# A turn with four rows on TensorE, three modulation rows moved, and a first query by halves of k

## The chip, the cores and the metric

The kernel runs on one core of one Trainium2 chip. The metric is the device time of the whole program in microseconds (us). Before the change it is 1743.99 us (median of 3 runs, 1739.26 to 1747.48). Nothing is split over cores, and all values are fp32.

## What is computed

The reference chains two transformer blocks over 256 tokens of width 1024. Shortened to its core:

```python
# first block
mod = silu(c) @ w_ada + b_ada                    # 1024 x 6144; shift1, scale1, gate1, shift2, scale2, gate2
h = rms_norm(x, norm1_w) * (1 + scale1) + shift1
q, k, v, cb, cc, cx, iq, ik, iw = split(h @ w_in)
x = x + gate1 * (mix(attention_of_the_64_best(q, k, v, iq, ik, iw), conv(cb, cc, cx)) @ w_out)
h2 = rms_norm(x, norm2_w) * (1 + scale2) + shift2
x = x + gate2 * peer_ffn(h2)                     # per token 8 heads x 16 experts:
#   a = gelu(peer_u[expert] . h2);  out = sum(g * a * peer_v[expert])
# second block; a context of 256 further tokens goes through the same weights
mod_x, mod_c = silu(c_2) @ w_ada_2 + b, silu(c_ctx) @ w_ada_2 + b   # 1024 x 9216, nine vectors each
x   = x   + 0.5 * g1x * swiglu(modulate(rmsnorm(x),   sh1x, sc1x), w13_ffn1, w2_ffn1)
ctx = ctx + 0.5 * g1c * swiglu(modulate(rmsnorm(ctx), sh1c, sc1c), w13_ffn1, w2_ffn1)
q, k, v, g, f, ga, gf = split(modulate(rmsnorm(x), sh2x, sc2x) @ w_in_2)     # kc, vc the same of ctx
x = x + g2x * ((sigmoid(ga) * retention(q, k, v, kc, vc, g) + sigmoid(gf) * fourier(f)) @ w_out_2)
x = x + 0.5 * g3x * swiglu(modulate(rmsnorm(x), sh3x, sc3x), w13_ffn2, w2_ffn2)
return rmsnorm(x, norm_final)
```

## The kernel before

The program is a hand-written order on each engine with semaphores between them. PE is TensorE, DVE VectorE, ACT ScalarE, POOL GpSimd, SP the engine that starts the weight loads.

**Weights.** They are read in slabs of 128 x 4096 words (2 MB; `w2_ffn` 1.4 MB) into a ring in SBUF of four slots (three from the context on). `slab_order` lists them in the order in which TensorE uses them, `slots_of` gives each a slot, and SP goes through the list in order: for each slab it waits until the slab that lay in the slot is released, then starts the load (L1209). So a slab that waits for its slot also holds up all that stand behind it on SP. Most slabs are split before use into an upper part rounded to fp32r (ACT, L1325) and the rest (POOL L1244 in the first block, DVE L1837 otherwise), in four pieces, and are multiplied in three fp32r products.

**Modulation rows.** `MODS` numbers 30 slabs of `w_ada` and `w_ada_2`, each giving 512 columns of the modulation. A "row" is eight matmuls of 32 x 512 on TensorE (`row_of`); two to four rows share a PSUM bank (`ROW_GROUPS`), are copied out by ACT and turned into columns by four small matmuls (`mod_turn`). The first four rows (0 to 3) give shift1 and scale1 and stand first of all; rows 22 to 24 give the gate g2x and are used near the end. Before, rows 22 and 23 have buffers of their own (`gap_slab`), row 24 lies in the ring:

```python
IN_ROWS, GATE_ROWS = {0: 23, 10: 24}, (25, 26, 27)
```

that is, row 22 stands after the norm of the turn, row 23 after hidden block 0 and row 24 after hidden block 10 of the feed-forward; their turn (`OUT_TURNS`) stands in the second half of the feed-forward.

**Start.** Rows 0 to 3, one turn, then the first norm's result times scale plus shift, block k by block (eight blocks of 128 features): DVE scales (L1919), ACT makes the upper part (L1359), DVE the rest (L1925). The index query `iq` (two groups, four weight pieces, 96 matmuls of 256 columns) is the first product, then the index key `ik`.

**Experts.** 256 rows (128 a token tile) are gathered by POOL from HBM, 1 MB each. DVE takes the dot products (L2324) in batches of two rows. For tile 0 TensorE adds the weighted rows with a diagonal matrix from ACT (`add_row`), for tile 1 DVE adds them (`sum_batch`, L2335). Beside this TensorE does the context's feed-forward, keys (`kc`) and values (`vc`).

**The turn** (from tile 1's last rows to the feed-forward of tile 1, tag `f1`): DVE adds all but the last two rows and sets `experts`; TensorE transposes this sum into PSUM (`expert_turn`), adds the last two rows, DVE adds the result to x (L2238), ACT squares, TensorE sums the squares, ACT and DVE make the norm, TensorE starts hidden block 0. SP's list at this place (`tail_at` is the first slab of `f1`):

```python
sp.dma_start(gap_slab[j], dram["w_ada_2"][MODS[GAP + j][1]])  # j = 0, 1, right behind slab tail_at
sp.wait_ge(sem("experts_added"), 1)                           # then four loads of late constants
```

The late constants are 1.8 MB (decay masks, DFT, rope) and are used from the second half of `f1` on. `f1` has eleven hidden blocks with a `w13_ffn1` slab each and eight output blocks with a `w2_ffn1` slab each. Then follow the projections of the second block (gf, f, ga, query rq, key rk, value rv, rg), the retention and the last feed-forward.

## Time and profile before

| what | value |
|---|---|
| median of the runs | 1743.99 us (1739.26 to 1747.48) |
| the profiled execution | 1742.14 us, its span 1740.2 us |
| busy: PE, PE weight loads, DVE, ACT, POOL | 1633.1, 1463.8, 1172.2, 662.5, 412.1 us |
| mean granted clock of TensorE | 0.973 |
| HBM over the span | 310 GB/s; 403 to 424 GB/s in most of the expert stage |

The profiled execution lies 1.85 us under the median. Busy TensorE time is a modelled length, so gaps and what ended them tell more than the share. The stages on the trace's time axis: start and first block to 241 us, experts to 1024 us, the turn to 1039 us, `f1` to 1152 us, projections to 1429 us, retention and output to 1537 us, last feed-forward to 1733 us.

### The profile page before, as it was taken

How to read it: one execution, taken by the hardware profiler on the slowest of the kernel's cores; microseconds unless marked ns; L12 is line 12 of the kernel's file. 1: busy time of each engine (PE TensorE's matmuls, PEld its weight loads, DVE VectorE, ACT ScalarE, POOL GpSimd, SP SyncE). 2: the span in 40 equal slices, each digit the busy share in tenths (PEclk: the TensorE clock that was granted, in tenths of full speed). 3: DMA queues.
4: the chain of work that ended last, by engine and by line, in shares of the span. 5: the costliest groups of instructions: out<-in, count | busy, mean ns of one | idle time of the engine just before them, and what ended most of it. 6: DMA issues, size and time to landing. Idle time of an engine off the chain costs nothing.

```text
span 1740.2 us, 28793 instructions
## 1 busy us (share of the span) xinstructions
PE 1633.1 (94%) x11530; PEld 1463.8 (84%) x11530; DVE 1172.2 (67%) x1985; ACT 662.5 (38%) x1265; POOL 412.1 (24%) x327
## 2 busy tenths in 40 slices
PE   5999889996899899999999989989999999999997
PEld 3978679996898899998898547879988986989997
DVE  3565458985998596788888687655556447665554
ACT  3434323332433353333112137544334432354443
POOL 0563424442444543434443310000000000000000
PEclk7999999998999999999999999989999999999999
DMA  9568699999999999999999999865474430445442
GB/s 387 227 264 368 248 424 418 405 403 422 408 409 420 417 364 423 422 420 418 420 413 421 420 386 362 322 230 194 157 302 177 188 145 24 176 189 194 179 167 91
DMA packets 58162, 540.58 MB, mean 311 GB/s; under 512 B 6448, under 2 KB 6576, under 8 KB 7728
## 3 DMA queue, kind: packets, MB, share of 16 engines
q1 hardware_dynamic: 21024, 269.27, 39.2%
q0 software_dynamic: 37008, 269.50, 37.7%
q8 instruction: 91, 1.49, 0.3%
q14 instruction: 39, 0.32, 0.0%
HBM read 537.70 MB, written 1.05 MB: 310 GB/s over the span
## 4 chain that ended last, share of the span: by engine, by line
PE 54%; DMA 23%; DVE 13%; issue 7%; ACT 2%; POOL 1%; SPq 0%; POOLq 0%; DVEq 0%; ACTq 0%
PE psum L485 54%; DMA arena<-in_experts,idx_stage 17%; DVE arena L2335 4%; DMA ring<-in_w_ada 2%; DMA ring<-in_w_ffn 2%; DVE arena L2324 2%; DMA ring<-in_w_in 1%; POOL arena L1272 1%; DVE ring_r L1837 1%; DMA ring<-in_w_out 1%; ACT ring_r L1325 0%; DVE arena_r L1903 0%; DVE small L2324 0%; DVE arena L2443 0%; DVE x_t L2238 0%
## 5 line engine op out<-in xcount | busy, mean ns | idle before, releaser
L2324 DVE CUSTOM_DVE_ANT_0 arena<-arena 128x1024 f32<-128x1024 f32 x256 | 313.6, 1225 | 142.7 <-DMA arena<-in_experts,idx_stage 135.6
L1837 DVE TENSOR_TENSOR ring_r<-ring,ring_r 128x1024 fp32r<-128x1024 f32 (+1 forms) x216 | 258.6, 1214 | 213.5 <-ACT ring_r L1325 212.3
L1272 POOL DMA_INDIRECT arena<-in_experts,idx_stage x256 | 303.4, 1185 | 356.8 <-DVE arena L2335 152.1
L1325 ACT ACTIVATE ring_r<-ring 128x1024 fp32r<-128x1024 f32 (+1 forms) x216 | 222.8, 1047 | 194.6 <-PE psum L485 136.3
L485 PE MATMUL psum<-small_r,ring_r 128*128 128x256 f32 x1600 | 289.1, 284 | 5.9 <-DVE h_t_r L1925 4.1
L485 PE MATMUL psum<-small,arena 128*128 128x128 f32 x2080 | 252.4, 283 | 30.2 <-ACT small L1699 29.4
L485 PEld LDWEIGHTS psum<-small,arena 128*128 128x128 f32 x2080 | 247.6, 199 | 34.3 <-ACT small L1699 27.6
L485 PEld LDWEIGHTS psum<-small_r,ring_r 128*128 128x128 f32 x1600 | 246.8, 190 | 11.3 <-issue 10.8
L485 PE MATMUL psum<-h_t,ring 128*128 128x256 f32 (+1 forms) x1360 | 247.4, 340 | 2.1 <-ACT h_t L1581 2.1
L485 PEld LDWEIGHTS psum<-h_t,ring 128*128 128x128 f32 x1360 | 218.7, 191 | 24.8 <-issue 3.8
L485 PE MATMUL psum<-arena_r,ring_r 128*128 128x256 f32 x1552 | 227.2, 281 | 2.8 <-DVE arena_r L1903 2.8
L485 PE MATMUL psum<-h_t_r,ring_r 128*128 128x256 f32 x800 | 224.3, 280 | 0.0
L485 PEld LDWEIGHTS psum<-arena_r,ring_r 128*128 128x128 f32 x1552 | 202.7, 189 | 3.2 <-DVE arena_r L1903 3.2
L1755 ACT ACTIVATE small<-small 128x2 f32<-128x2 f32 x127 | 25.8, 203 | 457.5 <-DVE small L2324 457.4
L2335 DVE SCALAR_TENSOR_TENSOR arena<-arena,small 128x1024 f32<-128x1024 f32 x125 | 160.6, 1285 | 4.7 <-ACT small L1692 0.3
L485 PEld LDWEIGHTS psum<-h_t_r,ring_r 128*128 128x128 f32 x800 | 152.2, 190 | 0.1
L485 PEld LDWEIGHTS psum<-ring 128*128 128x128 f32 x1056 | 121.9, 194 | 4.3 <-DVE ring L2271 2.9
L485 PE MATMUL psum<-ring 128*128 128x128 f32 x1056 | 122.3, 277 | 3.0 <-DVE ring L2271 2.8
L485 PE MATMUL psum<-arena,ring 128*128 128x256 f32 (+1 forms) x704 | 118.7, 330 | 0.0
L485 PEld LDWEIGHTS psum<-arena,ring 128*128 128x128 f32 x704 | 107.3, 193 | 9.4
L1244 POOL TENSOR_TENSOR ring_r<-ring,upper 128x1024 fp32r<-128x1024 f32 x34 | 86.5, 2566 | 118.6 <-ACT upper L1325 76.4
L485 PE MATMUL psum<-arena_r,upper 128*128 128x256 f32 x512 | 96.6, 291 | 11.3 <-DVE arena_r L1925 5.6
(263 smaller groups left out, 1701.0 us busy)
## 6 DMA issues: line engine op xcount, KB each, us to landing
ring<-in_w_ffn SPq DMA_DIRECT2D x34, 2048.0 KB
ring<-in_w_in SPq DMA_DIRECT2D x31, 2048.0 KB, 11.1
ring<-in_w_ada SPq DMA_DIRECT2D x25, 2048.0 KB, 10.9
ring<-in_w_ffn SPq DMA_DIRECT2D x24, 1408.0 KB
arena<-in_w_ada SPq DMA_DIRECT2D x5, 2048.0 KB, 13.2
ring<-in_w_out SPq DMA_DIRECT2D x4, 2048.0 KB
ring<-in_peer_wq SPq DMA_DIRECT2D x4, 2048.0 KB, 18.2
ring<-in_p_ret SPq DMA_DIRECT2D x4, 2048.0 KB
```

Source lines behind the costliest of these rows:

```text
L485: return nc.tensor.matmul(o, a, b, start=first, stop=last)
L1244: nc.gpsimd.tensor_tensor(whole(i, ring_r), whole(i, ring), upper(i).bitcast(F32), ALU.subtract).then_inc(lo_made, 1)
L1272: nc.gpsimd.indirect_dma_start(rows[slot % GBUF], None, dram["experts"], bass.IndirectOffsetOnAxis(ap=idx_stage[:, slot:slot + 1], axis=0) ...
L1325: nc.scalar.activation(upper(i), whole(i, ring), ACT.Copy).then_inc(hi_made, 1)
L1755: nc.scalar.activation(acts[:, n % 8, :], dots[:, n % 8, :], ACT.Gelu_apprx_tanh).then_inc(sem("gelus"), 1)
L1837: nc.vector.tensor_tensor(whole(i, ring_r), whole(i, ring), upper(i).bitcast(F32), ALU.subtract).then_inc(lo_made, 1)
L2324: step(nc.vector.tensor_tensor_reduce(u, u, h2[:, n // PER_TILE, :], 1.0, 0.0, ALU.mult, ALU.add, dots[:, n % 8, s:s + 1]), sem("dots"))
L2335: ins = STT(y_sum, row, weight, y_sum, ALU.mult, ALU.add)
```

## The change

* The first four rows are taken in the order 0, 2, 1, 3 in two groups. Rows 0 and 2 give shift and scale of the blocks k = 0 to 3, rows 1 and 3 those of k = 4 to 7. The `iq` slab is loaded third. `iq` is done by halves of k in two held PSUM banks: group 0 and group 1 over the first half, with row 1 and row 3 in between, then both over the second half. DVE makes the rests of the first four pieces (before: two, POOL the others). `ROW_GROUPS`, `FIRST_SLOTS` and `LATER_SLOTS` follow from this.
* `PE_BATCHES = 2`: TensorE adds four rows at the turn instead of two, DVE two less.
* The last context value group (`vc7`) moves from the expert stage into the turn: half of it before the sum of squares, half behind it. Its slab is released behind the second half. Its bank is that of `yt1_0`, the first half of the experts' sum. ACT takes the square root's table before the squares and splits the first pieces in another order.
* Rows 22, 23 and 24 leave the turn and `f1` (`gap_slab` is gone). Their slabs are in the ring, row 22 in the middle of rk, row 23 between rk and rv, row 24 in the middle of rv; their turn stands behind the first group of rg. The late constants are loaded behind the third slab of `f1`. The waits for them move behind the hidden blocks.

The diff, cut:

```diff
-IN_ROWS, GATE_ROWS = {0: 23, 10: 24}, (25, 26, 27)
-ROW_GROUPS = [(0, 1, 2, 3), (4, 5, 6, 7), (8, 9), (10, 11), (12, 13, 14, 15), (16, 17, 18), (19, 20, 21),
+GATE_ROWS, KEY_ROWS, ROW_HOME = (25, 26, 27), (22, 23, 24), {22: 1, 25: 1, 28: 0, 29: 1}
+LATE_AFTER = 2
+PE_BATCHES = 2
+ROW_GROUPS = [(0, 2), (1, 3), (4, 5, 6, 7), (8, 9), (10, 11), (12, 13, 14, 15), (16, 17, 18), (19, 20, 21),
               (22, 23, 24), (25, 26, 27), (28,), (29,)]
-IN_TURNS, OUT_TURNS = {}, {1: 7}
+FIRST_SLOTS, LATER_SLOTS = (0, 1, 2, 3, 0, 1), (3, 0, 2, 1)
-CTX_FIRST, CTX_SECOND = QUERY + 5 + 4 * (ALONE + AHEAD), 122 - 4 * (ALONE + AHEAD)
+CTX_FIRST, CTX_SECOND = QUERY + 5 + 4 * (ALONE + AHEAD), 120 - 4 * (ALONE + AHEAD)
...
-    first = (mods[:4] + w_in(0) + [("w_idx", 0, KD * 136)] + mods[4:5] + w_in(1) + mods[5:6] + w_in(2) + mods[6:7] + w_in(3)
+    first = (mods[0:3:2] + w_in(0) + mods[1:4:2] + [("w_idx", 0, KD * 136)] + mods[4:5] + w_in(1) + mods[5:6] + w_in(2) + mods[6:7] + w_in(3)
...
-              + proj("q")[:1] + mods[27:28] + proj("q")[1:] + proj("k") + proj("v") + proj("g") + ...
+              + proj("q")[:1] + mods[27:28] + proj("q")[1:] + proj("k")[:1] + mods[22:23] + proj("k")[1:] + mods[23:24] + proj("v")[:2] + mods[24:25] + proj("v")[2:] + proj("g") + ...
...
# TensorE, start
-            mod_steps(1, 4)
+            mod_row_of(2)
+            mod_turn(unturned.pop(0))
...
-            split_feature("iq", 2, h1_hi, h_lo_1, "act", need=norm_need(0))
+            held_banks = [hold_bank() for _ in range(2)]
+            def first_keys(i, half):
+                o = psum[:, held_banks[i], :]
+                two = [next_piece(2 * i + j if half == 0 else j) for j in range(2)]
+                for k in range(4 * half, 4 * half + 4):
+                    pe.wait_ge(sem("h_split"), k + 1)
+                    last = [three(o[:, j * L:(j + 1) * L], w_hi[:, k, :], w_lo[:, k, :], h1_hi(k), h_lo_1[:, k, :],
+                                  k == j == 0, k == KD - 1 and j == 1) for j, (_, w_hi, w_lo) in enumerate(two)]
...
+            first_keys(0, 0)
+            late_mod_row(1)
+            first_keys(1, 0)
+            late_mod_row(3)
+            mod_turn(unturned.pop(0))
+            first_keys(0, 1)
+            first_keys(1, 1)
...
# TensorE, turn
             expert_turn(1)
-            for s in range(BATCH):
+            for s in range(PE_BATCHES * BATCH):
                 pe.wait_ge(sem("diag"), SLOTS + s + 1)
-                add_row(1, NT * SLOTS - BATCH + s, SLOTS + s, False, s == BATCH - 1)
-            squares_by_block("x1", tokens=slice(P, L))
-            gap_mod_row(22)
+                add_row(1, NT * SLOTS - PE_BATCHES * BATCH + s, SLOTS + s, False, s == PE_BATCHES * BATCH - 1)
+            o_norm, o_value = begin("ss_x1", "act"), begin("vc7", "act")
+            last_value_half(o_value, 0)
+            for k in range(KD):
+                pe.wait_ge(sem("sq_x1"), k + 1)
+                last = mm(o_norm[:, P:L], ones[:], sq2[:, k, P:L], k == 0, k == KD - 1)
+            end(last)
+            end(last_value_half(o_value, 1))
+            release()
...
# SP
-                if n == tail_at:
-                    for j in range(2):
...
-                        sp.dma_start(gap_slab[j], dram["w_ada_2"][MODS[GAP + j][1]]).then_inc(gap_landed[j], 16)
+                if n == tail_at + LATE_AFTER:
                     sp.wait_ge(sem("experts_added"), 1)
...
# ACT, turn
-            norm_hi("x1", 1, mod2_v[:, 0, :, 0], ["yt1_0", "yt1_1"], between={KD: lambda: split_until(first_pieces + 1)},
-                    tokens=last_tile)
-            mod_row_of(22)
+            nc.scalar.activation(stat[:, 14:15], eps, ACT.Sqrt)
+            norm_hi("x1", None, None, ["yt1_0", "yt1_1"], between={4: lambda: split_until(first_pieces),
+                                                                  KD: lambda: split_until(first_pieces + 1)}, tokens=last_tile)
+            split_until(first_pieces + 2)
+            normed_hi(1, mod2_v[:, 0, :, 0], h_hi, tokens=last_tile)
+            split_until(first_pieces + PIECES - 1)
+            copy_out("vc7", vc[:, 0, 3 * BANK:4 * BANK])
+            tile_ff_act("f1")
             act.wait_ge(sem("late"), 64)
-            tile_ff_act("f1")
...
# DVE, experts
-                if PER_TILE <= n < BATCHES - 1:
+                if PER_TILE <= n < BATCHES - PE_BATCHES:
                     sum_batch(n)
...
-                if n == BATCHES - 2:
+                if n == BATCHES - PE_BATCHES - 1:
                     step(nc.vector.memset(stat[:, 0:1], 0.0), sem("experts"))
```

**How the order on the engines changes.** The first place is the turn on TensorE. `psum<-ring,h_t` of 128x512 are the value groups (eight matmuls each), `early,arena` the transposes of the sum, `small,arena` the added rows (eight each), `small,ones` the sum of squares, `32x512` a modulation row, and `ring_r,small_r` hidden block 0. Before:

```order
L485 MATMUL psum<-ring,h_t 128x512 x64
L485 MATMUL psum<-early,arena 128x128 x8
L485 MATMUL psum<-small,arena 128x128 x16
L485 MATMUL psum<-small,ones 128x128 x8
L485 MATMUL psum<-arena,silu 32x512 x8
L485 MATMUL psum<-ring_r,small_r 128x512
```

and after:

```order
L484 MATMUL psum<-ring,h_t 128x512 x56
L484 MATMUL psum<-early,arena 128x128 x8
L484 MATMUL psum<-small,arena 128x128 x32
L484 MATMUL psum<-ring,h_t 128x512 x4
L484 MATMUL psum<-small,ones 128x128 x8
L484 MATMUL psum<-ring,h_t 128x512 x4
L484 MATMUL psum<-ring_r,small_r 128x512
```

Seven value groups instead of eight stand ahead of the transposes, four rows instead of two behind them, and the eighth group lies in two halves around the sum of squares, in the place of row 22.

The second place is SP's list from the context's last slabs on; `in_w_ffn` of 4096 words are the slabs of `f1`, `in_w_ada` those of rows 22 and 23. Before:

```order
L1209 DMA ring<-in_w_in 128x4096 [waits group_done] x6
L1209 DMA ring<-in_w_ffn 128x4096 [waits row_landed6,group_done]
L1223 DMA arena<-in_w_ada 128x4096 [waits row_free_dve]
L1223 DMA arena<-in_w_ada 128x4096 [waits group_done]
L1228 DMA arena<-in_late 128x2048 [waits experts_added]
L1228 DMA arena<-in_late 128x512 x3
```

and after:

```order
L1251 DMA ring<-in_w_in 128x4096 [waits group_done] x6
L1251 DMA ring<-in_w_ffn 128x4096 [waits row_landed6,group_done]
L1251 DMA ring<-in_w_ffn 128x4096 [waits group_done] x2
L1264 DMA arena<-in_late 128x2048 [waits experts_added]
L1264 DMA arena<-in_late 128x512 x3
L1251 DMA ring<-in_w_ffn 128x4096 [waits group_done] x8
```

The second and third slab of `f1` stand where the two row slabs stood. The second takes the slot of the last value slab (slot 1), so the `group_done` that it waits for is that of the second half of `vc7`; the third and the late constants stand behind it.

The third place is DVE at the start: `mod` is the bias added to the modulation, `h_t` the scaled blocks, `arena_r` their rests, `ring_r` the rests of weight pieces. Before:

```order
L2039 TENSOR_TENSOR mod<-mod,prm 128x16
L1911 SCALAR_TENSOR_TENSOR cols<-mod,prm 128x8
L1919 SCALAR_TENSOR_TENSOR h_t<-x_t,cols,rstd 128x256 x4
L1837 TENSOR_TENSOR ring_r<-ring,upper_53 128x8x128 x2
L1919 SCALAR_TENSOR_TENSOR h_t<-x_t,cols,rstd 128x256
L1925 SCALAR_TENSOR_TENSOR arena_r<-h_t,mod,arena_r 128x256
```

and after:

```order
L2081 TENSOR_TENSOR mod<-mod,prm 128x2x4
L2083 SCALAR_TENSOR_TENSOR cols<-mod,prm 128x4
L2086 SCALAR_TENSOR_TENSOR h_t<-x_t,cols,rstd 128x256 x4
L2074 SCALAR_TENSOR_TENSOR arena_r<-h_t,mod,arena_r 128x256 x2
L1875 TENSOR_TENSOR ring_r<-ring,upper_53 128x8x128 x2
L2074 SCALAR_TENSOR_TENSOR arena_r<-h_t,mod,arena_r 128x256 x2
L1875 TENSOR_TENSOR ring_r<-ring,upper_53 128x8x128 x2
L2081 TENSOR_TENSOR mod<-mod,prm 128x2x4
L2083 SCALAR_TENSOR_TENSOR cols<-mod,prm 128x4
L2086 SCALAR_TENSOR_TENSOR h_t<-x_t,cols,rstd 128x256 x4
L2074 SCALAR_TENSOR_TENSOR arena_r<-h_t,mod,arena_r 128x256 x4
```

The chain bias, scale, blocks stands twice, each time for four blocks, with four weight pieces in its first part.

## Rows read from the trace of the kernel before

**Rows 1.** The page's chain that ended last, shares of the span by engine.

```profile
PE 54%; DMA 23%; DVE 13%; issue 7%; ACT 2%; POOL 1%; SPq 0%; POOLq 0%; DVEq 0%; ACTq 0%
```

**Rows 2.** Chain in order of time, first block: start, length, what.

```profile
38.65 70.59 PE psum L485 x488
109.25 11.40 DMA ring<-in_w_in
```

**Rows 3.** Windows: stretch, length, busy by engine (instructions), granted clock, DMA share, GB/s.

```profile
23.00:33.00 10.00, 7.40 (x36) 2.54 (x28) 0.00 (x0) 0.60 (x1) 0.00 (x0) 0.50 1.02 434
33.00:43.00 10.00, 4.37 (x21) 4.38 (x21) 9.03 (x20) 8.41 (x16) 0.40 (x1) 0.50 0.88 372
43.00:53.00 10.00, 10.00 (x83) 9.90 (x82) 0.00 (x0) 6.31 (x11) 9.97 (x5) 1.00 0.00 0
984.00:1020.00 36.00, 36.00 (x85) 15.95 (x84) 30.65 (x37) 6.99 (x24) 13.48 (x11) 1.00 0.99 403
...
1292.00:1429.00 137.00, 136.81 (x906) 123.65 (x905) 77.00 (x88) 56.85 (x64) 0.00 (x0) 1.00 0.50 190
```

**Rows 4.** Timeline, TensorE and DVE, turn: start, length, engine, instruction, idle before and releaser.

```profile
984.63 36.64 PE L485 MATMUL psum<-ring,h_t 128*128 128x512 f32 x85
...
1017.85 2.60 DVE L2335 SCALAR_TENSOR_TENSOR arena<-arena,small 128x1024 f32<-128x1024 f32 x2
...
1024.63 2.02 PE L485 MATMUL psum<-early,arena 128*128 128x128 f32 x16 [3.36 <-DVE small L2362]
...
1026.49 3.74 PE L485 MATMUL psum<-small,arena 128*128 128x128 f32 x32
...
1029.44 3.05 DVE L2238 SCALAR_TENSOR_TENSOR x_t<-psum,mod,x_t 128x128 f32<-128x128 f32 x8 [3.69 <-PE psum L485]
...
1033.98 1.92 PE L485 MATMUL psum<-arena,silu 128*32 128x512 f32 x16
...
1039.35 0.47 PE L485 MATMUL psum<-ring_r,small_r 128*128 128x512 f32 x1 [3.45 <-DVE h_t_r L1925]
```

**Rows 5.** Timeline of the start, TensorE and DVE.

```profile
21.90 3.01 PE L485 MATMUL psum<-ring,silu 128*32 128x512 f32 x16 [2.88 <-DMA ring<-in_w_ada]
...
26.79 3.64 PE L485 MATMUL psum<-ring,silu 128*32 128x512 f32 x16 [1.89 <-DMA ring<-in_w_ada]
...
31.15 1.87 PE L485 MATMUL psum<-early,small 128*128 128x4 f32 x8 [0.72 <-ACT small L1348]
...
35.35 2.35 DVE L1837 TENSOR_TENSOR ring_r<-ring,upper 128x1024 fp32r<-128x1024 f32 x2
...
52.12 3.62 PE L485 MATMUL psum<-h_t,ring 128*128 128x256 f32 x16
```

**Rows 6.** TensorE's timeline: the turn of rows 22 to 24; row 26.

```profile
1121.97 0.95 PE L485 MATMUL psum<-early,small 128*128 128x6 f32 x8
...
1258.73 1.92 PE L485 MATMUL psum<-ring,silu 128*32 128x512 f32 x16
```

**Rows 7.** Chain in order of time: second slab of f1; a hidden block; row 24.

```profile
1034.50 12.93 DMA ring<-in_w_ffn
...
1098.50 5.58 PE psum L485 x24
...
1110.08 1.85 PE psum L485 x16
```

**Rows 8.** Timeline of SP at the turn: issue of the late constants.

```profile
1032.65 1.81 SPq L1228 DMA_DIRECT2D arena<-in_late  x4
```

**Rows 9.** DMA issues by line: KB each, us from issue to landing.

```profile
x_t<-in_x SPq DMA_DIRECT2D x1, 1024.0 KB, 5.0
```

**Rows 10.** Timeline of f1: ACT takes slab three; TensorE starts hidden block 3.

```profile
1053.57 2.96 ACT L1325 ACTIVATE ring_r<-ring 128x1024 fp32r<-128x1024 f32 x3 [0.46 <-DMA ring<-in_w_ffn]
...
1061.91 0.48 PE L485 MATMUL psum<-ring_r,small_r 128*128 128x512 f32 x1
```

**Rows 11.** Waits of TensorE from 1163 to 1440: total, times, longest.

```profile
PE psum L485 <- DVE ring_r L1837: 1.8, 2, 1.6
```

More of the change, by code:

```diff
@@ L195, in choice_made, with value_chunk @@
     return next(n for n in range(PER_TILE) if choice_due(n) >= step)
+def value_chunk(i):
+    c, t = divmod(i, NT)
+    return c, NT - 1 - t if i >= 6 else t
 def block_heads(g):
@@ L409, in program @@
         landed = [sem(f"slab_landed{i}") for i in range(RING)]
-        gap_landed = [sem(f"gap_landed{i}") for i in range(2)]
         row_landed = [sem(f"row_landed{i}") for i in range(GBUF)]
@@ L514, in mod_row_of, with hold_bank, give_bank @@
                 release(row_of(m, next_slab(*MODS[m])))
+            def hold_bank():
+                at_bank[0] %= len(cycle)
+                bank = cycle.pop(at_bank[0])
+                if bank in tenant:
+                    pe.wait_ge(*tenant[bank])
+                return bank
+            def give_bank(bank):
+                at_bank[0] %= len(cycle)
+                cycle.insert(at_bank[0], bank)
+                at_bank[0] += 1
             def row_of(m, slab):
@@ L521, in row_of @@
                 if b == 0:
[L522 to L526 removed]
+                    open_bank[group] = hold_bank()
                 bank = open_bank[group]
@@ L613, in split_feature, with split_token @@
                             piece_end(last, f"{tag}{n}" if ends else None)
-            def split_token(tag, count, h_hi, h_lo):
-                for i in range(count):
+            def split_token(tag, count, h_hi, h_lo, start=0):
+                for i in range(start, start + count):
                     o = [begin(f"{tag}{NT * i + t}", "act") for t in range(NT)]
@@ L1069, in context @@
                         yield
-                for i in range(8):
-                    c, t = divmod(i, NT)
-                    if t == 0:
+                for i in range(7):
+                    c, t = value_chunk(i)
+                    if i % NT == 0:
                         w = next_slab("w_in_2", 4 + c).rearrange("p (k n) -> p k n", k=KD)
@@ L1079, in context, with last_value_half @@
                     ctx_end(f"vc{i}", last)
-                    if t == NT - 1:
+                    if i % NT == NT - 1:
                         release()
                     yield
+                last_values.append(w)
+            def last_value_half(o, half):
+                for k in range(4 * half, 4 * half + 4):
+                    last = mm(o[:, 0:BANK], h_t[:, k, 0:P], last_values[0][:, k, :], k == 0, k == KD - 1)
+                return last
             cycle[:] = range(BANKS - 2)
@@ L1238, in _ @@
         def _(pool):
-            pool.wait_ge(lo_made, 2)
+            pool.wait_ge(lo_made, PIECES)
             pool.wait_ge(sem("h_split"), KD)
-            for i in range(2, first_pieces):
+            for i in range(PIECES, first_pieces):
                 pool.wait_ge(hi_made, i + 1)
@@ L1351, in square, with normed_hi @@
                 nc.scalar.activation(flat(dst[:, 0:kb, :]), flat(src), ACT.Square).then_inc(sem("sq_" + tag), 1)
-            def normed_hi(m, shift, hi, between={}, tokens=slice(0, L)):
-                for k in range(KD):
-                    if k in between:
-                        between[k]()
+            def normed_hi(m, shift, hi, tokens=slice(0, L), blocks=range(KD)):
+                for k in blocks:
                     act.wait_ge(sem("h_scaled"), KD * m + k + 1)
@@ L1375, in mod_row_of @@
                     return
-                if 2 <= g and m < GAP:
-                    act.wait_ge(group_done, index[f"mod{ROW_GROUPS[g - 2][0]}"] + 1)
+                if g != 2 and g and m < GAP:
+                    act.wait_ge(group_done, index[f"mod{ROW_GROUPS[max(g - 2, 0)][0]}"] + 1)
                 copy_out(f"row{m}", mod_row_at(g))
@@ L1503, in _ @@
             norm_root("n1")
-            mod_steps(0, 4)
-            split_until(1)
-            normed_hi(0, mod1[:, 0:8], h_hi_1, {5: lambda: split_until(2)})
-            split_until(PIECES - 1)
+            for half in range(2):
+                mod_row_of(2 + half)
+                mod_turned(half)
+                normed_hi(0, mod1[:, 0:8], h_hi_1, blocks=range(4 * half, 4 * half + 2))
+                if half == 0:
+                    split_until(1)
+                normed_hi(0, mod1[:, 0:8], h_hi_1, blocks=range(4 * half + 2, 4 * half + 4))
+                if half == 0:
+                    split_until(PIECES - 1)
             whole_h(0, mod1[:, 0:8])
@@ L1677, in context @@
                     copy_out(f"kc{i}", flat(kc_t[:, 2 * i:2 * i + 2, :]))
-                for i in range(8):
-                    c, t = divmod(i, NT)
+                for i in range(7):
+                    c, t = value_chunk(i)
                     yield done_at[f"vc{i}"] + 3
@@ L1711, in gate_and_diagonal @@
                         diagonal(g, g)
+                if n >= BATCHES - PE_BATCHES:
+                    for s in range(BATCH):
+                        diagonal(BATCH * n + s, SLOTS + BATCH * (n - BATCHES + PE_BATCHES) + s)
             def last_diagonals():
@@ L1982, in tile_ff_dve @@
                 for i in range(8):
+                    if i == 0:
+                        v.wait_ge(sem("late"), 64)
                     if i < RH:
```

139 lines of the change are left out of this document (67 added, 72 removed).

## The prediction

> **What bounds the kernel now.** I read the page's chain by engine first, then the chain in order of time, then the timelines of the two places that the change rewrites (start and turn), then the windows and waits of the projections. The chain by engine [rows 1] shows TensorE and DMA as the path: TensorE in the first block and the projections, the gathers in between. In the first block TensorE runs in one piece from the first index query at 38.65 on, and the next wait, at 109.25, is for a slab whose load TensorE's own release started [rows 2]. So what the start gains reaches the expert stage, and that stage, with its 403 GB/s at a DMA share of 0.99 [rows 3], then simply starts and ends earlier. In the projections TensorE is busy 136.81 of 137.00 us [rows 3]: there every added matmul counts in full. At the turn TensorE has holes of 3.36 us ahead of the transposes and 3.45 us ahead of hidden block 0 [rows 4]: there matmuls are free as long as nothing waits for them. So the question for each moved piece is whether it leaves a hole or a full stretch, and which of the two it enters.
>
> **Start.** Before, four slabs must have come, 4.9 us each (21.90, 26.79 [rows 5]). The matmuls of the last row end at 30.43, 0.72 later its turn starts (1.87), and 5.6 us behind the turn's end at 33.02 stands the first query matmul at 38.65; the index key starts at 52.12 [rows 2, 5]. After, rows 0 and 2 are the first two slabs; the second comes 4.9 us before 21.90 and its row ends at about 19.0. With 0.72, a turn of 0.95 [rows 6] and the same 5.6 us the first query matmul stands at 26.3, 12 us earlier. But the work is now in series on TensorE with two rows in it. A matmul takes 0.208 us at the lower clock (4.37 us for 21) and 0.120 at the upper (10.00 for 83) [rows 3]; half a group is 24 of them, 5.0 or 2.9. Before, the clock was 0.50 from 23 to 43 and back at 1.00 some 4.4 us after the first query matmul [rows 3]. With the same 4.4 us at the lower level: first half of group 0 to 31.1, row 1 (1.92 [rows 6]) 33.0, first half of group 1 35.9, row 3 37.8. The second chain to the first matmul is the 5.6 less the two weight pieces (2.35 [rows 5]): 37.8 + 0.72 + 0.95 + 3.3 = 42.8. Then 48 matmuls, 5.8: index key at 48.6 instead of 52.12, a gain of 3.5. If the clock falls once more in the 5 us hole, 4.4 us at the lower level lose 2.2 and 1.3 is left. Ends: with a clock that never falls 46.7, a gain of 5.4; with one that stays low until row 3 is through (26.3 + 5.0 + 3.64 + 5.0 + 3.64, [rows 3, 5]) 55.3, a loss of 3. I take -3.0, near the first. POOL loses two pieces and DVE gets them; they lie ahead of matmuls that wait for rows anyway.
>
> The row shows the clock at 0.50 in 23 to 33 although TensorE is 7.40 of 10 us busy, with row matmuls and waits between them [rows 3]. The Trainium skill (TensorE: Matmul & The Clock Gate, "What's actually happening") says that the lower level is the default and that activity releases it; by this rule a start cut into short bursts with holes is the very pattern that keeps the lower level, and its result is the third rival below.
>
> **Turn.** The sum on DVE that the transposes wait for is complete after the sums at 1017.85, so at 1020.45; the next pair of sums, as long (2.60), is gone [rows 4], and the transposes start 4 us earlier. But behind them stand four rows instead of two: 2.02 + 2 x 3.74 = 9.5 us, to 1030.0; before, 1026.49 + 3.74 = 1030.2 [rows 4]. DVE's 2.6 us have become 3.7 on TensorE, and nothing is won. The eighth value group (16 of the 85 records of 36.00 us, 6.8 us [rows 3]) leaves a stretch that was full up to 1021.27 [rows 4]; but what comes next cannot start before 1020.5, so TensorE now idles about 6 us there instead of 3.36. If the clock falls in that, the rows end up to 2 us later; before, 3.36 us left it at the upper level. Between 0 and 2 I take 0.5. In the turn the group's halves of 3.4 us each lie around the sum of squares: the first waits for the bank of `yt1_0` (four of the eight adds of 3.05 us [rows 4], begun 0.8 ahead of the rows' end), so rows' end + 0.7 + 3.4 + 2 (eight matmuls as in a row, 1.87) + 3.4 = rows' end + 9.5, about 1039.6 to 1040. Until the holes' end TensorE before needed 9.1 us from the rows' end to hidden block 0 (1030.2, 1039.35 [rows 4]). The root without its table would make that shorter, but block 0 stands behind the second half: 1039.6 to 1040 too, nothing won.
>
> **f1.** The second slab of `f1` takes the slot of the last value slab, and SP issues it when the second half of `vc7` is done: 1039.6 or later, where before it was issued at 1034.50 and landed 12.93 later [rows 7], behind row 23's slab and the late constants (issued up to 1034.46 [rows 8]). Alone in the queue it needs less: 1 MB took 5.0 [rows 9], one MB more at 4.9 us a slab makes about 7.4. It lands at 1047.0 to 1047.4, as before. The DMA engines stand idle for some 13 us, because the two slabs behind it and the late constants wait on SP too. Then come the third slab (+4.9; before +6.1, 1047.43 to 1053.57 [rows 7, 10]), the late constants (1.8 of 2.1 MB, +4.2) and the fourth (+4.9): it lands at 1061.0 to 1062.6. Its first piece is split 2.2 us later (ACT 1.0 [rows 10], DVE 1.2 [rows 5]), so hidden block 3 starts at 1063.2 to 1064.8 instead of 1061.91 [rows 10], 1.3 to 2.9 later. From there the blocks run at TensorE's pace as before, without row 24 (-1.85 [rows 7]). Rows 22 and 23 stood in holes (row 22 at 1033.98 [rows 4], row 23 in the wait for the second slab), so they give nothing back. The hidden blocks end 0.5 us earlier to 1.1 later; with the 0.5 of the clock I take +1.0. The turn of rows 22 to 24 leaves the second half of f1: -0.95 [rows 6].
>
> A page prices the lone slab otherwise: DMA: Bandwidth & Descriptors, "Anatomy of one DMA", of the Trainium skill gives a fixed 2.0 us plus bytes over 436 GB/s, an estimate of 6.8 us for 2 MB, by which the sum would be 0.6 lower; it was measured on the other issue path, and no row here shows a lone slab.
>
> **Keys and values.** Three rows enter a full stretch: 3 x 1.92 = 5.8, and their turn 0.95 [rows 6]. Each adds a slab load, and two slabs are then released 1.92 us apart. The same pattern stands in ga and rq, and TensorE waited 1.8 us for pieces there in all, 1.6 of them in one place [rows 11]. Lower bound no wait, upper bound 1.6 at each of three rows; I take 1.7. Together +8.4.
>
> **Sum.** -3.0 + 1.0 - 0.95 + 8.4 = +5.5 on the profiled execution of 1742.14: 1747.6. That execution lies 1.85 under the median of the runs, so 1749.4 for the median; I write 1749. This is +0.3%, inside what a measurement of this kernel can tell from no change (0.5%, 8.7 us).
>
> **Rivals.** (1) The turn is relieved. Two row slabs fewer are in the stream, and the norm has no table load; if the second slab comes early enough, the eleven blocks run at TensorE's pace (5.58 [rows 7] and 0.2 for a transpose) from 1039.7 to 1103.3 instead of up to row 24's end at 1111.9 [rows 7]: -8.6. With the start's -5.4, -0.95 and 6.7 for the rows: -8.2, 1736. For it: two slabs less in a stream that was full. Against it: the second slab waits for the second half of `vc7` by the order of the program. (2) Slower: the rows push the weight slabs behind them in keys and values. With 12.93 from issue to landing [rows 7] and 2.2 for the split, a slab issued as the second of two needs 15.1 us, and TensorE has 96 matmuls of 0.120 and a row, 13.4 us of work, until then; from 11.2 us landing on it waits. At 1.7 a row and once more for the value slab behind each, 3.4: 3 x (1.92 + 3.4) + 0.95 = 16.9 instead of 8.4, sum +14, 1758; at one wait a row 3 x 3.62 + 0.95 = 11.8, sum +8.9, 1753. For it: 12.93 occurs. Against it: the waits in rq came to 1.8 for three rows. (3) The start loses: the halves run at the lower clock until row 3 is through, +3 instead of -3.0: sum +11.5, 1755.
>
> **How the numbers follow.** Forecast 60%, its own range 1744 to 1754 from the bounds above (start -5.4 to +3, clock 0 to 2, waits 0 to 4.8, seldom all on one side). Rival 1 13%, rival 2 15%, rival 3 12%. The range for 8 in 10 reaches half way into rival 1 and through most of rivals 2 and 3: 1738 to 1757. The limits of 0.5% are 1735.3 and 1752.7. Faster: half of rival 1 and little else, 0.08. Slower: two thirds of rivals 2 and 3 and a tenth of the forecast less a little for overlap, 0.23. Same: 0.69.
>
> **What would show it.** Start: the first query matmul at 26 to 27, the index key 1 to 4 us earlier than 52.12, the clock low in part of the halves. Turn: transposes at about 1020.5 and hidden block 0 at 1039 to 1041, both less the start's gain; SP's second slab issued only behind the second value half. f1: a hole in TensorE ahead of blocks 1 and 3. Projections: three rows of 1.92 and the turn, the stretch from rk to rg longer by 7 to 9. I am wrong if the second slab is issued before 1035, if the rows bring waits above 2 us each, or if the expert stage itself becomes longer or shorter by more than the start's shift: its steps on DVE and ACT are paced anew (112 pieces instead of 114 in tile 1), which I cost at nothing since the gathers bound it.

## The result, and the profile after

| | before | changed |
|---|---|---|
| median of 7 runs each | 1743.99 us | 1749.67 us |
| lowest to highest | 1739.23 to 1747.48 | 1749.18 to 1752.66 |
| profiled execution (span) | 1742.14 (1740.2) | 1749.26 (1747.4) |

The ratio is 1.0043 with a 95% interval of 1.0029 to 1.0057: some 0.4% slower, clear of none at all and inside the 0.5% that counts as no change here. The forecast was 1749. The two profiled executions differ by 7.1 us, the medians by 5.7.

The page's chain by engine has the same shape as before [rows 1], with 2% more of it on TensorE:

```profile
PE 56%; DMA 22%; DVE 12%; issue 6%; ACT 2%; POOL 1%; POOLq 0%; SPq 0%; DVEq 0%; ACTq 0%
```

**Start.** TensorE's timeline of the changed kernel (start, length, engine, instruction, idle before and its releaser):

```profile
17.65 1.92 PE L484 MATMUL psum<-ring,silu 128*32 128x512 f32 x16 [1.73 <-DMA ring<-in_w_ada]
20.28 1.05 PE L484 MATMUL psum<-early,small 128*128 128x2 f32 x8 [0.71 <-ACT small L1384]
26.93 0.77 PE L484 MATMUL psum<-arena_r,upper 128*128 128x256 f32 x2 [5.59 <-DVE ring_r L1875]
...
32.32 1.98 PE L484 MATMUL psum<-ring,silu 128*32 128x512 f32 x16
...
37.27 1.92 PE L484 MATMUL psum<-ring,silu 128*32 128x512 f32 x16
39.97 1.05 PE L484 MATMUL psum<-early,small 128*128 128x2 f32 x8 [0.78 <-ACT small L1384]
43.89 0.77 PE L484 MATMUL psum<-arena_r,upper 128*128 128x256 f32 x2 [2.87 <-DVE arena_r L2074]
...
52.18 3.62 PE L484 MATMUL psum<-h_t,ring 128*128 128x256 f32 x16
```

The first query matmul stands at 26.93 instead of 38.65 [rows 2], rows 1 and 3 lie between the halves (32.32, 37.27), the second halves begin at 43.89, and the index key at 52.18: where it was, 52.12 [rows 5]. What took the gain shows in the windows of that stretch (length, busy by engine, granted clock, DMA share, GB/s):

```profile
22.50:32.70 10.20, 5.77 (x28) 5.40 (x32) 7.39 (x12) 5.50 (x8) 0.00 (x0) 0.51 0.95 403
32.70:43.00 10.30, 7.55 (x64) 4.54 (x56) 1.65 (x6) 1.58 (x4) 0.00 (x0) 0.99 0.74 278
43.00:49.80 6.80, 5.91 (x28) 5.94 (x29) 1.94 (x5) 4.10 (x11) 0.00 (x0) 0.52 0.50 198
```

The clock is at its lower level through the whole first half of group 0 and, having fallen again in the wait of 2.87 us, through most of the second halves. In time order the chain goes on as before [rows 2], with the wait for the same slab at 109 us:

```profile
26.93 12.31 PE psum L484 x80
...
43.89 65.29 PE psum L484 x440
...
109.20 10.97 DMA ring<-in_w_in
```

**Turn and f1.** The chain of the turn in order of time:

```profile
1021.71 8.29 PE psum L484 x72
...
1031.74 8.91 PE psum L484 x32
...
1040.67 7.81 DMA ring<-in_w_ffn
...
1048.56 1.06 ACT ring_r L1361
...
1049.64 1.24 DVE ring_r L1875
...
1051.02 8.29 PE psum L484 x24
```

and SP's own line there, with the issues of slabs:

```profile
1019.43 22.04 SPq L1251 DMA_DIRECT2D ring<-in_w_ffn  x3
1041.51 2.39 SPq L1264 DMA_DIRECT2D arena<-in_late  x4
```

SP issues the first slab at 1019.43, and its next only when the second half of `vc7` has released the slot: 1040.67. The slab takes 7.81, its first piece 1.06 on ACT and 1.24 on DVE, and hidden block 1 starts at 1051.02. TensorE's timeline has what it did until then:

```profile
1021.71 2.02 PE L484 MATMUL psum<-early,arena 128*128 128x128 f32 x16 [1.45 <-DVE small L2415]
1023.57 7.31 PE L484 MATMUL psum<-small,arena 128*128 128x128 f32 x64
...
1040.07 0.79 PE L484 MATMUL psum<-ring_r,small_r 128*128 128x512 f32 x1
...
1051.02 0.76 PE L484 MATMUL psum<-ring_r,small_r 128*128 128x512 f32 x1 [3.79 <-DVE ring_r L1875]
```

The transposes at 1021.71, four rows to 1030.88, block 0 at 1040.07 against 1039.35 before [rows 4]; then, behind block 0, 3.79 us of waiting, in which the clock falls: block 1 takes 8.29 where a block takes 5.58 [rows 7].

**Keys and values.** TensorE's groups from 1291.7 to 1440 (count, busy, mean ns), and its waits from 1160 to 1440 (total, times, longest):

```profile
L484 PE MATMUL psum<-ring,silu 128*32 128x512 f32 x48 | 5.8, 598 | 0.0
...
L484 PE MATMUL psum<-early,arena 128*128 128x6 f32 x16 | 1.9, 243 | 0.0
```

```profile
PE psum L484 <- DVE ring_r L1875: 2.6, 5, 1.2
```

Three rows, 5.8 us; two turns, 1.9, where before one of them stood here; 2.6 us of waits for pieces instead of 1.8 [rows 11].

### The profile page after: what moved, and what is told of

It reads as the page before. It is cut to its first block, busy times and chain, and to the rows that moved or that the text cites. A ratio compares the mean times of both kernels' runs of the same rounds, so it can differ in the third digit from the quotient of the medians.

```text
span 1747.4 us, 28882 instructions
## 1 busy us (share of the span) xinstructions
PE 1639.2 (94%) x11570; PEld 1469.1 (84%) x11570; DVE 1178.4 (67%) x1987; ACT 663.6 (38%) x1270; POOL 405.2 (23%) x325
## 4 chain that ended last, share of the span: by engine, by line
PE 56%; DMA 22%; DVE 12%; issue 6%; ACT 2%; POOL 1%; POOLq 0%; SPq 0%; DVEq 0%; ACTq 0%
PE psum L484 56%; DMA arena<-in_experts,idx_stage 17%; DVE arena L2388 4%; DMA ring<-in_w_in 2%; DVE arena L2377 2%; DMA ring<-in_w_ada 1%; DVE ring_r L1875 1%; POOL arena L1308 1%; DMA ring<-in_w_out 1%; DVE arena_r L1941 0%; DMA ring<-in_w_ffn 0%; DVE small L2377 0%; POOL idx_stage L1301 0%; DVE arena L2495 0%; DVE rstd L1932 0%
## 5 line engine op out<-in xcount | busy, mean ns | idle before, releaser
L484 PEld LDWEIGHTS psum<-arena_r,ring_r 128*128 128x128 f32 x1552 | 206.2, 192 | 1.7 <-DVE arena_r L1941 1.7
L1280 POOL TENSOR_TENSOR ring_r<-ring,upper 128x1024 fp32r<-128x1024 f32 x32 | 81.8, 2576 | 122.8 <-ACT upper L1361 122.8
```

The source lines that it names most:

```text
L484: return nc.tensor.matmul(o, a, b, start=first, stop=last)
L1280: nc.gpsimd.tensor_tensor(whole(i, ring_r), whole(i, ring), upper(i).bitcast(F32), ALU.subtract).then_inc(lo_made, 1)
```

## The experiments

Each kernel was timed beside the kernel before in five rounds. In the profiles I read five marks. **Key**: start of the index key. **S**: SP's issue of the first slab behind the gathers, which waits for the last gathered row but one (1018.27 before, 1019.43 in the changed kernel); the last row lands 2.41 us later (2.40 or 2.41 in the twelve traces that show it; the texts on record for e9 and e11 reckon with about 2.7). **Block 0**: its start behind S. **To gf**: from S to the first matmul of `gf` (1163.15, 1163.39). **To f2**: from there to the first matmul of the second feed-forward (1540.50, 1548.89); keys and values lie in it.

| kernel | ratio to before | key | block 0 | to gf | to f2 |
|---|---|---|---|---|---|
| before | 1 | 52.12 | 21.08 | 144.88 | 377.35 |
| changed | 1.0043 [1.0029, 1.0057] | 52.18 | 20.64 | 143.96 | 385.50 |
| e1 slots of f1 | 1.0027 [1.0010, 1.0043] | 50.03 | 22.46 | 141.07 | 384.70 |
| e2 old turn | 1.0004 [0.9985, 1.0022] | 50.54 | 21.09 | 137.80 | 384.35 |
| e3 old start | 1.0057 [1.0037, 1.0077] | 50.43 | 19.54 | 142.43 | 385.04 |
| e4 fillers | 1.0029 [1.0014, 1.0043] | 49.20 | 21.36 | 145.08 | 386.29 |
| e5 vc7 back | 0.9996 [0.9985, 1.0007] | 51.01 | 19.98 | 137.39 | 385.10 |
| e6 rows in the wait | 0.9985 [0.9974, 0.9996] | 50.16 | 23.63 | 141.19 | 379.69 |
| e7 = e6 + fillers | 0.9966 [0.9956, 0.9977] | 46.71 | 24.57 | 141.50 | 377.73 |
| e8 fitted fillers | 1.0012 [0.9999, 1.0024] | 47.95 | 19.54 | 145.93 | 385.67 |
| e9 f1's slab first | 1.0041 [1.0026, 1.0056] | 46.63 | 21.08 | 155.18 | 379.40 |
| e10 before + fillers | 0.9978 [0.9965, 0.9991] | 49.64 | 22.74 | 145.51 | 376.02 |
| e11 = e9, other slots | 0.9969 [0.9956, 0.9981] | 46.46 | 21.07 | 141.00 | 380.57 |

### e1: the slots of f1

```diff
-            slot = (n - tail_at) % SPLIT_RING
+            slot = (n - tail_at + 2) % SPLIT_RING
```

> The changed kernel (1749.7 us), but the slabs of f1 take the ring slots in the order 2, 0, 1 instead of 0, 1, 2, so that the third slab, not the second, takes the slot that the last value group vc7 still reads. Theory A (the second slab, issued only at 1040.67 behind vc7's second half, makes the hole of 3.8 us ahead of hidden block 1 and the late blocks behind it): the second slab is issued with the first, lands before 1034, hidden block 1 follows block 0 without a hole, block 3 starts 4 to 6 us earlier than 1065; 1744 to 1746. Theory B (the blocks are held by something else next: the third slab or the late constants come too late as well): block 3 moves by less than 1.5; 1748.5 to 1750.

Measured 1.0027, some 2.8 us under the changed kernel by the two ratios, though their intervals overlap. The chain of e1:

```profile
1022.23 9.92 PE psum L484 x72
...
1046.33 3.07 PE psum L484 x12
...
1049.41 10.53 DMA ring<-in_w_ffn
...
1062.49 5.56 PE psum L484 x23
```

The hole ahead of block 1 is gone. The next thing late is the fourth slab: it takes the slot of the first, is issued when block 0 has been read (1049.41), stands behind the third slab and the late constants, and needs 10.53. From S to `gf` the stretch is 2.9 us shorter, and block 3 starts 42.7 us behind S instead of 45.7, 3 us earlier, between the two theories. Theory A holds for the hole, but only in part for the time: B's next hold-up is there too. One thing is not the slots' doing: in e1 TensorE waited 3.61 us ahead of the transposes instead of 1.45, the clock fell right behind that wait, and transposes and rows took 9.92 us in the chain instead of 8.29.

### e2 and e5: the old turn, and vc7 alone

e2 (PE_BATCHES 1, the old norm, `vc7` among the gathers) and e5 (`vc7` back, the rest of the new turn kept). Of e5:

```diff
-                for i in range(7):
+                for i in range(8):
...
-            o_norm, o_value = begin("ss_x1", "act"), begin("vc7", "act")
-            last_value_half(o_value, 0)
...
-            end(last_value_half(o_value, 1))
-            release()
+            squares_by_block("x1", tokens=slice(P, L))
```

> The changed kernel, but with the turn of the kernel before: one batch of four rows on DVE more and two rows on TensorE only, vc7 back among the gathers, the norm at the turn with its table load. Rows 22 to 24 stay between keys and values. Theory A (four rows on TensorE win nothing over DVE's pair, and vc7 in the turn holds back the second slab): hidden block 0 starts within 1 us of where it does now, the second slab is issued with the first, the blocks run at TensorE's pace of 5.8 us; 5 to 7 us faster than the changed kernel, 1743 to 1745. Theory B (the new turn is the part that pays, and its loss would have been seen without it): the turn is 2 to 4 us longer and the time 1750 to 1753.

> The changed kernel (1749.9 us beside the earlier runs), with vc7 alone back among the gathers; four rows on TensorE, the new norm at the turn and everything else stay. It parts the two halves of the new turn. Theory A (vc7 is the whole loss of the turn: it holds back the second slab and lies on TensorE ahead of block 0; four rows on TensorE cost nothing): as with the old turn (1742.1), 1741 to 1744. Theory B (four rows on TensorE cost too): 1745 to 1748, block 0 later than 18.5 us behind the last gathered row's landing. Theory C (neither alone): 1748.5 or more.

Both take as long as the kernel before, 1.0004 and 0.9996; e5's interval ends below that of the changed kernel, and the difference is 0.0047, 8.2 us. SP's line and TensorE's of e5:

```profile
1020.20 4.05 SPq L1244 DMA_DIRECT2D ring<-in_w_ffn  x3
```

```profile
1040.18 0.77 PE L484 MATMUL psum<-ring_r,small_r 128*128 128x512 f32 x1 [3.81 <-DVE h_t_r L1948]
```

Three slabs are issued within 4.05 us, none waits for the turn, and no hole follows block 0. Four rows on TensorE and the new norm cost nothing (block 0 at 19.98) and save at most 1.1 us against the old turn in e2 (21.09). `vc7` in the turn is the whole loss there, 6.6 us from S to `gf`. The slot order alone gave back 2.9 of these (e1), in spite of the clock that fell at its transposes. The table parts them: from block 0 to `gf` the changed kernel needs 123.3 us, e1 118.6 and e5 117.4, so the late second slab costs about 4.7 and 0.7 lie ahead of block 0 (20.64 against 19.98). The 1.2 that e1 leaves, in which its late fourth slab lies, is less than single profiles differ by: the four kernels that keep the changed kernel's turn and slots (changed, e3, e4, e8) need 122.9 to 126.4 there. `vc7` won nothing where it left: from the gathers' first transfer to S it is 778.9 us in the changed kernel and in e5.

### e3: the old start

```diff
-    first = (mods[0:3:2] + w_in(0) + mods[1:4:2] + [("w_idx", 0, KD * 136)] + ...
+    first = (mods[:4] + w_in(0) + [("w_idx", 0, KD * 136)] + ...
...
-            first_keys(0, 0)
-            late_mod_row(1)
...
+            mod_steps(1, 4)
+            split_feature("iq", 2, h1_hi, h_lo_1, "act", need=norm_need(0))
```

> The changed kernel, but with the start of the kernel before (rows 0 to 3 first, then the index query in one piece). Theory A (the new start gains 12 us at the first query matmul and gives them back at the lower clock, so that the index key stands where it stood, 52.1 to 52.2): within 0.7 us of the changed kernel, 1749 to 1750.5. Theory B (the start's gain of 3.0 of the prediction is there, and a loss elsewhere hides it): 1752 to 1753. Theory C (the new start costs): 1747 to 1748.

1.0057, and the intervals overlap: the times don't say whether the new start is worth 2 us or nothing. The profiles say more of the start itself. Its key stands at 50.43:

```profile
26.73 3.53 PE L481 MATMUL psum<-ring,silu 128*32 128x512 f32 x16 [2.97 <-DMA ring<-in_w_ada]
...
37.64 0.77 PE L481 MATMUL psum<-arena_r,upper 128*128 128x256 f32 x2 [5.63 <-DVE arena_r L1931]
...
50.43 3.62 PE L481 MATMUL psum<-h_t,ring 128*128 128x256 f32 x16
```

Without fillers the key of the new start stood at 52.18, 50.03, 50.54, 51.01 and 50.16 (mean 50.8), that of the old at 52.12 and 50.43 (51.3). The start's gain is 0.5 us with a spread of 2, not 3.0.

### e4, e8 and e10: fillers in the start

Matmuls without a reader, in a bank of their own. e8, the changed kernel:

```diff
             mod_row_of(0)
+            keep_busy(2)
             mod_row_of(2)
+            keep_busy(1)
             mod_turn(unturned.pop(0))
+            keep_busy(11)
...
             late_mod_row(3)
+            keep_busy(1)
             mod_turn(unturned.pop(0))
+            keep_busy(5)
```

(e4 has 4, 2, 14, 2 and 8; e10 is the kernel before with 2, 5, 5, 1 and 11 in its own holes.)

> The changed kernel with matmuls added whose result nobody reads, 128x256 by 128x128 in float32 into a bank of their own, in TensorE's holes of the start: 4 behind row 0, 2 behind row 2, 14 behind the first turn, 2 behind row 3, 8 behind the second turn (0.33 us each at the upper clock). Theory A (the lower clock at 22.5 to 32.7 and 43.0 to 49.8 follows from the holes, and is what ate the start's gain): the clock stays at 1.00 there, the index key starts at 47 to 48 instead of 52.2, and this reaches the end: 1744.5 to 1746. Theory B (the clock falls there anyway, or the fillers run at the lower clock and delay the halves): the index key at 52 to 57, 1749 to 1754. Theory C (the key comes early, but the slab at 109 us takes it back): key at 47 to 48, time within 1 us of 1749.7.

> The changed kernel with the same smaller fillers alone. In the run with the larger ones the lower clock was gone from the start, but they ran 1 us beyond the holes and the index key stood at 49.20. Theory A (with the overrun gone the key gains that too): index key at 47 to 48, 1745 to 1746.5. Theory B (the smaller fillers leave holes in which the clock falls again): a stretch at the lower clock between 22 and 50 us, key at 49 to 52, 1747 to 1750.

> The kernel before with fillers in the holes of its own start: 2, 5 and 5 behind rows 0, 1 and 2, 1 behind row 3, 11 behind the turn, of 0.45 us each. It shows what the new start is worth once the clock is taken out: with fillers the changed kernel had its index key at 47.95, and without 52.18; before has it at 52.12. Theory A (the clock is all: the old start gains as much from it): no lower clock from 22 to 43, row 3 at 1.9 instead of 3.64 us, first query matmul at 35.5 to 36.5, index key at 47 to 48.5, time 0.997 to 0.9985 of before. Theory B (the new start is worth its 3 to 4 us when the clock stays up): index key at 50 to 52, time 0.999 to 1.000 of before.

The windows of e8, the same stretches as above:

```profile
22.50:32.70 10.20, 9.46 (x62) 7.05 (x61) 8.02 (x14) 5.50 (x8) 0.00 (x0) 1.00 0.93 395
32.70:43.00 10.30, 9.55 (x67) 7.00 (x67) 3.38 (x10) 3.31 (x9) 0.00 (x0) 1.00 0.92 352
43.00:49.80 6.80, 6.80 (x52) 6.59 (x52) 0.21 (x1) 5.35 (x10) 1.74 (x1) 1.00 0.38 125
```

1.00 in all three, where the changed kernel has 0.51, 0.99 and 0.52; nothing but TensorE's idle time was changed. The fillers and the key:

```profile
21.89 5.00 PE L484 MATMUL psum<-early,ones 128*128 128x256 f32 x22
...
39.16 2.40 PE L484 MATMUL psum<-early,ones 128*128 128x256 f32 x10
...
47.95 3.62 PE L484 MATMUL psum<-h_t,ring 128*128 128x256 f32 x16
```

The key is 4.2 us earlier than in the changed kernel's profile, the gathers' first transfer in the chain 2.2 (238.35 instead of 240.55), and the ratio is 0.0031 lower (5.4 us). So theory A holds for the key and the clock; how much of it reaches the end is less sure from e8 alone, whose median of 1747.86 lies above the 1745 to 1746.5 expected and only 1.8 under the changed kernel's. The cleaner pair is e6 and e7 (below), timed in the same rounds with only the fillers between them: the key 3.4 us earlier (50.16 to 46.71), the first transfer 3.5 (240.82 to 237.30), the median 3.7. A gain in the start does reach the end. e4's fillers ran past the holes and gave less, 49.20, and its interval overlaps the changed kernel's. In e10 the old start gains from the clock as well, 1.0000 to 0.9978, with the key at 49.64 (its fourth slab came later than in the kernel before: row 3 at 28.09 instead of 26.79 [rows 5]). The time is as theory A has it, the key lies between the two:

```profile
28.09 1.92 PE L485 MATMUL psum<-ring,silu 128*32 128x512 f32 x16 [1.73 <-DMA ring<-in_w_ada]
...
49.64 3.62 PE L485 MATMUL psum<-h_t,ring 128*128 128x256 f32 x16
```

With the clock up the keys of the new start stand at 46.5 to 48.0 (four runs), that of the old at 49.64 (one run): then the new start is worth 1.7 to 3.2 us, of which the late slab in e10 may be 1.3.

### e6, e7, e9 and e11: two of the three rows in the wait of the old turn

e6 is e2 with this (shortened; the two rows and their slabs leave the keys), e7 is e6 with e8's fillers:

```diff
-    tail = ffn(1)
+    tail = mods[22:24] + ffn(1)
...
             squares_by_block("x1", tokens=slice(P, L))
+            mod_row_of(KEY_ROWS[0])
+            mod_row_of(KEY_ROWS[1])
```

> The kernel with the old turn and rows 22 to 24 between keys and values (1742.1 us), but rows 22 and 23 moved from there into TensorE's wait of 5.30 us ahead of hidden block 0; their slabs come first in the ring behind the gathers, the late constants behind f1's third slab. Theory A (a row costs nothing in that hole and 1.92 us plus a wait between keys and values): two rows of 1.92 and some 0.8 of waits less, 4 to 5 us faster, 1737 to 1738.5; block 0 within 0.7 us of where it stood. Theory B (the two slabs ahead of f1's make its first or third slab late, as much as they win): a hole of 1 to 4 us ahead of block 0 or block 3, 1740 to 1743.

> The kernel before this one in the list (rows 22 and 23 in the wait of the old turn), and matmuls without a reader in the start's holes, sized so as to end before the holes do: 2, 1, 11, 1 and 5 of 0.45 us (0.45 is what one took in the run with fillers). Theory A (the clock stays up in the start, and what it saves reaches the end): index key at 47 to 48 us, 3 to 4 us faster than without, 1733 to 1735. Theory B (the slab waits and the gathers take it back): 1737 or more.

e6's TensorE and its chain:

```profile
1036.18 3.64 PE L484 MATMUL psum<-ring,silu 128*32 128x512 f32 x32
1042.47 0.47 PE L484 MATMUL psum<-ring_r,small_r 128*128 128x512 f32 x1 [2.65 <-DVE h_t_r L1943]
```

```profile
1022.72 13.62 DMA ring<-in_w_ffn
```

Keys and values are 4.7 us shorter than in e2 (384.35 to 379.69), as theory A says. But block 0 stands 2.5 later behind S (23.63 against 21.09), since its slab is third in the queue (1022.72, 13.62): theory B is there too, and so is its time, 1741.8 us. (The clock also fell at e6's transposes, which with the rows took 7.23 us instead of e2's 5.59; but the chain runs through the slab, which came later still.) What remains is not clear: 3.3 us by the ratios, whose intervals overlap, 0.3 by the medians. e7 takes off 3.7 more by the clock, as its theory A has it, though not down to the 1733 to 1735 that built on e6's forecast: 1738.1 us median, 0.9966, 0.0034 (5.9 us) under the kernel before and clear of it by its interval, though inside the 0.5% that counts as no change.

e9 is e7 with f1's first slab ahead of the two rows' (and the late constants behind f1's seventh slab), e11 is e9 with other slots:

```diff
-    tail = mods[22:24] + ffn(1)
+    tail = ffn(1)[:1] + mods[22:24] + ffn(1)[1:]
```
```diff
-            slot = (n - tail_at) % SPLIT_RING
+            slot = (n - tail_at + (n >= tail_at + SPLIT_RING)) % SPLIT_RING
```

> The kernel with rows 22 and 23 in the wait of the old turn and the fitted fillers (1738.1 us, 0.9966 of before), with two of its slabs exchanged: f1's first slab is issued ahead of the slabs of the two rows, and the late constants go behind f1's seventh slab. In that kernel block 0 stood 21.9 us behind the last gathered row's landing, with the old turn and the rows between the keys 18.4. Theory A (block 0 waits for the pieces of f1's first slab, which came third in the queue): block 0 at 18.4 to 19.2, 2.5 to 4 us faster, 1734 to 1736, ratio 0.994 to 0.996. Theory B (the two rows themselves push block 0): block 0 at 20.5 to 22, within 1 us of the kernel without the exchange.

> The kernel that was 1.0041 of before (f1's first slab ahead of the slabs of rows 22 and 23), with f1's second and third slab in the slots that the two rows leave, instead of the second in the slot of f1's own first, which block 0 is still reading. There block 0 stood 18.4 us behind the last gathered row's landing, as it was meant to, but the second slab was issued only at 1042.61, behind all of block 0, and hidden block 2 waited 10.27 us. Theory A (that slot is the whole loss): the second slab is issued when row 22 ends, some 13 us behind the last landing, no hole above 2 us ahead of blocks 1 to 4, 12 to 15 us faster than with the wrong slot, ratio 0.994 to 0.9965. Theory B (the order of the three slabs is wrong in itself, rows ahead of f1 were better): 0.997 or more, and 1738 or more.

e9 was to be 3 us faster than e7 and was 13 slower. Block 0 came where it should, but I had overlooked the slot of f1's second slab:

```profile
1034.62 0.47 PE L484 MATMUL psum<-ring_r,small_r 128*128 128x512 f32 x1 [0.83 <-DVE h_t_r L1956]
...
1052.85 0.77 PE L484 MATMUL psum<-ring_r,small_r 128*128 128x512 f32 x1 [10.27 <-DVE ring_r L1875]
```

```profile
1042.61 29.36 SPq L1256 DMA_DIRECT2D ring<-in_w_ffn  x6
```

The second slab waits for the slot that block 0 reads: issue 1042.61, and 10.27 us of hole ahead of block 1 (the text on record for e11 counts it as 2). It is the loss of the changed kernel's turn over again, larger. In e11 it takes the slot of row 22:

```profile
1034.10 1.92 PE L484 MATMUL psum<-ring,silu 128*32 128x512 f32 x16 [1.19 <-DMA ring<-in_w_ada]
1036.35 0.47 PE L484 MATMUL psum<-ring_r,small_r 128*128 128x512 f32 x1 [0.33 <-DVE h_t_r L1956]
```

Block 0 stands 21.07 behind S with two rows in front of it: as before, with one. e11 is 0.0072 (12.6 us) under e9, as theory A has it, but the whole is 0.9969, just outside A's range and no better than e7: what block 0 won, a later slab gave back, the one behind the late constants:

```profile
1067.27 12.24 DMA ring<-in_w_ffn
```

## Why the forecast of the time held, and which of its steps did not

**Start (-3.0): wrong, about -0.5.** The first query matmul was forecast for 26.3 and came at 26.93, the second halves for 42.8 and came at 43.89. The step that failed is the clock: "With the same 4.4 us at the lower level". It was low for all of group 0's first half and for most of the second halves, having fallen in the waits of 5.59 and 2.87 us; I had let it fall "once more in the 5 us hole" as a lesser case, and had it come back too soon. In the profiled pair the second halves began 1.1 us late and took 8.3 us instead of 5.8, which is the whole way from the key forecast at 48.6 to the one measured at 52.18. The Trainium skill (TensorE: Matmul & The Clock Gate, "What's actually happening") has the lower level as the default that activity releases; e8 agrees with it, 1.00 where it was 0.51 and 0.52, with only idle time filled. That rule stood in the prediction as the third rival, whose price of +3 was too high: the clock was back by 32.7, before row 3.

**Turn and f1 (+1.0 and -0.95): right to 1 us.** From S to `gf` the changed kernel needs 0.9 us less than before (144.88, 143.96), forecast 0.05 more. The parts: transposes at 1021.71 behind S at 1019.43, 2.3, where before it was 6.4, so 4 us earlier as forecast; rows' end at 1030.88 and block 0 at 1040.07, nothing won, as forecast; the second slab at 1040.67 (forecast 1039.6 or later), in 7.81 us (7.4). The estimate of 6.8 worked out from the Trainium skill (DMA: Bandwidth & Descriptors, "Anatomy of one DMA"), whose formula is for loads that GpSimd starts, lies 1.0 below these 7.81. The third slab stood 0.37 us behind this one; slabs issued when no other load was under way, with the next 5.5 us behind, took 7.63 and 7.68 to land (the fourth slabs of e2 and e5). Wrong in detail: that TensorE would idle 6 us ahead of the transposes (1.45; its value groups began 5.9 us later than before, at 972.03, behind a wait of 3.00 us for a slab), and that a hole would stand ahead of block 3 too. The clock did not fall at the transposes here, but it did in two of the five kernels with this turn (e1 and e4, behind waits of 3.61 and 3.33 us, 1.6 us lost each time); so the 0.5 set down for it was a fair term. In the changed kernel it fell in the wait for the second slab and made block 1 long, which put block 3 at 1065.1, 0.3 above the forecast, straight behind block 2.

**Keys and values (+8.4): right, +8.15.** By the means of the seven kernels with three rows there (384.35 to 386.29) and the two with none (377.35, 376.02) it is 8.6. The waits rose by 0.8 of the 1.7 set down; with 5.8 for the rows and 0.95 for their turn that makes 7.5, and the other 0.6 of this profile I have not placed.

**The sum.** +5.5 forecast; -0.5, -0.9 and +8.2 make +6.8; measured were +5.7 by the medians, +7.5 by the ratio. So the total held because the largest term was right and, by luck, the errors of the start (2.5) and of the turn (0.9) took each other back in part. The two profiles, 7.2 us apart by their spans, divide otherwise: the gathers' first transfer 0.5 earlier, from there to S 1.7 longer (777.2, 778.9), to `gf` 0.9 shorter, to f2 8.15 longer, from there to the end 1.2 shorter. The 1.7 is the prediction's third sign of being wrong, an expert stage longer by more than the start's shift, whose cost it put at nothing. The thirteen profiles do not settle it: that stretch was 776.6 to 783.6 us, 779.5 in the mean of the six kernels with four rows on TensorE and 778.5 in that of the seven with two.

**Rivals.** Rival 1 (f1 at TensorE's pace, -8.6) is what the change would have done with `vc7` left alone: e5 shows 6.6 to 7.5 us in that stretch. Its condition, that the second slab comes early, was the right one to name. Rival 2 (a wait of 1.7 or more at each row) did not happen.

## What to carry to other kernels

Before moving work, look up which buffer it holds: a group moved out of a full stretch costs what is queued behind its slot, here 6.6 us for 6.8 us of matmuls, and an own edit (e9) lost 13 us in the same way. Matmuls moved from a hole into a full stretch cost their length and a little more, here 2.4 us a row of 1.92 (e6), or 2.9 with a third of their turn. And a start cut into bursts should be priced at the lower clock until a profile shows the upper one; filling its waits is cheap to try.

## What the runs showed of the hardware

One filler, 128x256 by 128x128 in float32, takes 0.45 us at the upper clock (11 in 5.00, two records each; 0.33 was expected for e4), and the clock stayed at 1.00 through a wait of 0.74 us beside them, in e10 also through one of 1.73. In the changed kernel it fell during the waits of 5.59, 2.87 and 3.79 us shown above, and not in the one of 1.45 ahead of the transposes. The length of a wait does not decide it alone: ahead of the transposes e6 waited 2.88 us and its clock fell 1.2 us behind that, while the kernel before waited 3.36 us there and its clock stayed at 1.00 until 1039.8. The first lower stretch differs between traces of one and the same start: it begins at 22.2 to 24.2 us in five of them and lasted 10.2 us in the changed kernel's, with the key at 52.18, and 6.8 in the other four, with keys at 50.03 to 51.01.
